# Second layer from the down product to the gates as one flow of work instead of six stages

## The edit

All of these stages become one `Together` of seven Gemms and twenty works, with slots written out by hand. The attention runs its compressed branch last in each head and starts beside `z`; `compress` moves beside it. The convolution starts at the 18th of 24 win2g items and ends in the first merge items; it holds its six halves of banks in pairs, and so do the turns. The squares of the unit vectors, the scaling of the values and the turns are cut into steps. A chunk's first row tile is read out of `acc[0]` in the chunk's last item, for all Gemms under a `Together` but `co`. The inverse's first level is written directly, as unit matrix minus masked lower part, so that six levels of products remain. Two constants are waited for at the start, and one slot list of the first layer is changed.

```diff
@@ class Gemm
+                self.first_out = True
...
-            def out_dve(self, e, n):
+            def out_dve(self, e, n, tiles=range(TT)):
+
                 if self.both_act:
                     return
-                if not self.ea:
+                if not self.ea and 0 in tiles:
                     e.wait_ge(tile0_done, self.c + n + 1)
                     self.ed(e, n, 0)
-                e.wait_ge(item_done, self.b + (n + 1) * self.ipc)
-                self.ed(e, n, 1)
+                if 1 in tiles:
+                    e.wait_ge(item_done, self.b + (n + 1) * self.ipc)
+                    self.ed(e, n, 1)
@@ class Together, run
                         if j == 0 and q:
                             (g0, n0, _) = items[q - 1]
-                            (g0.out_act if k == "act" else g0.out_dve)(e, n0)
+                            (g0.out_act if k == "act" else g0.out_dve)(e, n0, (1,) if g0.first_out else (0, 1))
...
+                        if j == g.ipc - 1 and g.first_out:
+                            (g.out_act if k == "act" else g.out_dve)(e, n, (0,))
                     while done < len(slots) and slots[done] <= q:
                         next(work)
                         done += 1
@@ to_tiles
-                    if i >= B:
+                    if i >= B and not paired:
                         e.wait_ge(tr_out, base + i - B + 1)
+                    if i >= B and paired and i % 2 == 0:
+                        e.wait_ge(tr_out, base + i - B + 2)
...
-                    e.wait_ge(tr_done, base + i + 1)
+                    e.wait_ge(tr_done, base + (i | 1 if paired else i) + 1)
@@ the convolution
         def conv_pe(e):
-            for i in range(24):
-                if i >= 4:
-                    e.wait_ge(v_done, i - 3)
...
+            for p in range(CONV):
+                if p % 2 == 0:
+                    chunk_out(e, win2g, p // 2)
+                if p == 1:
+                    e.wait_ge(s_max, nsa.ub + 3 * N_H)
+                if p >= 3:
+                    e.wait_ge(v_done, 2 * p - 4)
+                for i in (2 * p, 2 * p + 1):
+                    for t in range(TT):
+                        mm = pe_.matmul(conv_bank(i)[:, t * P:(t + 1) * P], pg[:, t, i * P:(i + 1) * P], ident[:],
+                                        start=True, stop=True, is_transpose=True)
                 mm.then_inc(v_tr, 1)
@@ delta
-                for l in range(NL):
+                for l in range(1, NL):
                     for t in range(TT):
                         e.wait_ge(d_c, zl + 2 * l + t + 1)
-                        if l:
-                            e.wait_ge(d_Tc, zl + 2 * (l - 1) + t + 1)
+                        e.wait_ge(d_Tc, zl + 2 * (l - 1) + t + 1)
...
-                for t in range(TT):
-                    dve_.tensor_copy(TM[t], bc(ident[:], 4))
-                    dve_.tensor_copy(TR[t], bc(ident[:], 4))
...
+                    e.drain()
+                    dve_.tensor_tensor(TM[t], LT[t], bc(pair_rows, 4), ALU.mult).then_inc(d_l, 1)
+                    e.drain()
+                    dve_.tensor_tensor(TM[t], bc(ident[:], 4), TM[t], ALU.subtract)
...
+                    dve_.tensor_tensor(TR[t], LT[t], bc(lmask2[:, 0, :], 4), ALU.mult).then_inc(d_c, 1)
+                    level(1, t)
+                    e.drain()
+                    dve_.tensor_tensor(TR[t], bc(ident[:], 4), TR[t], ALU.subtract).then_inc(d_Tc, 1)
@@ the stages
-        stages.append(Together("gdn+merge", [merge], gdn))
+        I_2, I_G = down_b.n * down_b.ipc, down_b.n * down_b.ipc + 36
...
+        def delta_slots(first, later):
+
+            levels = [first + 2 + i // 2 for i in range(2, 2 * NL)]
+            return ([first - later] + [first + 1, first + 2] + levels, [first, first + 1, first + 2] + levels)
+        n0 = I_2 + 29
+        second = Together("second_block", [down_b, win2] + cmp + [z, win2g, merge], works, [
+            along_slots, from_(I_2, 4, 5, 5, 6, 6), ([I_2 + 5], [I_2 + 6]), from_(I_2, 7, 8),
+            (from_(I_2, 7, 8, 9, 11, 12), from_(I_2, 7, 8, 9, 10, 12)), (from_(I_2, 10, 13), from_(I_2, 11, 14)),
+            ([I_2 + 17], [I_2 + 18]), from_(I_2, 18, 19), (from_(I_2, 29, 29, 30), from_(I_2, 29, 30, 31)),
+            (list(range(n0, n0 + 28)), list(range(n0 + 1, n0 + 29))),
+            (from_(I_G, 17, 18, 19, 20, 21, 22, 22, 23, 23, 24, 24, 25, 26),
+             from_(I_G, 18, 19, 20, 21, 22, 23, 23, 24, 24, 25, 25, 26, 27)),
+            (from_(I_G, 21, 23, 24, 25, 26, 28), from_(I_G, 22, 24, 25, 26, 27, 29)),
+            from_(I_G, 27, 28, 29, 30), [I_G + 30],
+            (from_(I_G, 31, 31, 32, 32), from_(I_G, 32, 32, 33, 33)), [I_G + 33],
+            delta_slots(I_G + 34, 1), from_(I_G, 43, 43, 44, 44), delta_slots(I_G + 45, 0),
+            from_(I_G, 54, 54, 55, 55)],
...
+        stages.append(second)
```

More of the change, by code:

```diff
@@ L254, in build, with out_act @@
             both_act = False
-            def out_act(self, e, n):
-                if self.both_act:
+            def out_act(self, e, n, tiles=range(TT)):
+                if self.ea and 0 in tiles:
                     e.wait_ge(tile0_done, self.c + n + 1)
-                    self.ea(e, n, 0)
+                    self.ea(e, n, 0) if self.both_act else self.ea(e, n)
+                if self.both_act and 1 in tiles:
                     e.wait_ge(item_done, self.b + (n + 1) * self.ipc)
                     self.ea(e, n, 1)
-                elif self.ea:
-                    e.wait_ge(tile0_done, self.c + n + 1)
-                    self.ea(e, n)
-            def out_dve(self, e, n):
+            def out_dve(self, e, n, tiles=range(TT)):
                 if self.both_act:
                     return
-                if not self.ea:
+                if not self.ea and 0 in tiles:
                     e.wait_ge(tile0_done, self.c + n + 1)
                     self.ed(e, n, 0)
-                e.wait_ge(item_done, self.b + (n + 1) * self.ipc)
-                self.ed(e, n, 1)
+                if 1 in tiles:
+                    e.wait_ge(item_done, self.b + (n + 1) * self.ipc)
+                    self.ed(e, n, 1)
             def act(self, e):
@@ L536, in build, with to_tiles @@
         tr_groups = [0]
-        def to_tiles(pairs, scale=None, banks=None, per=4, ready=None):
+        def to_tiles(pairs, scale=None, banks=None, per=4, ready=None, paired=False):
             base = tr_groups[0]
@@ L1159, in start_pe @@
         def start_pe(e):
-            got(e, "ident")
+            got(e, "constants", 2)
             mix_turn(0)(e)
@@ L1902, in build @@
         pg = sb("pg", [P, TT, 3072], F32, arg)
+        argc = ExitStack()
+        cw2 = sb("cw2", [P, 24, 4], F32, argc)
+        cmt = sb("cmt", [P, 2, P], F32, argc)
         arn = ExitStack()
+        tt2 = sb("tt2", [P, 16, S], F32, arn)
         p2 = sb("p2", [P, TT, P2_N], F32, arn)
-        tt2 = sb("tt2", [P, 16, S], F32, arn)
         lp2 = sb("lp2", [P, 4 * TOE], F32, arn)
@@ L2091, in turn2 @@
         def turn2(name, chunk, first, tiles):
-            pe, act, dve, parts = to_tiles([
-                ((lambda t, c=first + i * P: p2[:, t, c:c + P]), tt2[:, tile, :]) for i, tile in enumerate(tiles)])
-            def pe_after(e):
-                for t in range(TT):
[L2097 to L2100, removed]
+            return Steps(name, *to_tiles([
+                ((lambda t, c=first + i * P: p2[:, t, c:c + P]), tt2[:, tile, :]) for i, tile in enumerate(tiles)],
+                ready=lambda e, part: chunk_out(e, win2, chunk + part)))
         def bias2(h):
@@ L2111, in nsa_pool @@
         def nsa_pool(e):
-            load(e, "w2c", w2c, t_in["w2c"], after=after_turn2)
-            toeplitz(e, "bias2", bias2, toe2, N_H, {k: (at_end[k], after_turn2) for k in at_end})
+            turned_k = {k: (fenced[k], second.through[k][W_TK]) for k in fenced}
+            toeplitz(e, "bias2", bias2, toe2, N_H, turned_k)
+            load(e, "w2c", w2c, t_in["w2c"])
+        pool_steps.append(nsa_pool)
         pool_steps.append(spill_x)
-        pool_steps.append(nsa_pool)
         flat_hi = oa_hi[:].rearrange("p a b -> p (a b)")
@@ L2157, in build @@
         along, along_slots = along_final()
-        w0 = down_b.n * down_b.ipc
-        stages.append(Together("down_b+win2", [down_b, win2], [
+        small2_works = [
             along, small2, turn2("turn_kv_c", 0, P2_KC, range(8, 12)), Steps("flat", None, flat_act, flat_dve, 2),
[L2161 to L2165, removed]
+            small2b, turn2("turn_q", 1, P2_Q, range(0, 8)), turn2("turn_k", 3, P2_KS, range(12, 16)),
+            Steps("rescale", None, None, rescale_dve, 2)]
         class Compress(Gemm):
@@ L2173, in tile @@
                 return a[:, c:c + P]
+        cmp = []
         for k, name in enumerate(("cmp_k", "cmp_v")):
@@ L2182, in build @@
             g.tiles = range(1, 2)
-            stages.append(g)
```

(147 more changed lines are left out.)

44 lines of the change are left out of this document (22 added, 22 removed).

## The program it belongs to

```python
x = x + conv_ffn(rms_norm(x, norm_ffn), w_up, conv_w, conv_b, w_down)     # its product is down_a, down_b
x = rms_norm(x, norm_final)
h = rms_norm(x, ln1_w);  proj = h @ w_in                                  # win2, z, win2g, merge
o_a = nsa_attention(nsa_q, nsa_kv, nsa_gate, ...)      # three branches a head: compressed, selected, window
qkv = silu(causal_depthwise_conv(gdn_qkv, conv_w))     # 24 tiles of 128 columns, 4 taps
o_b = gated_delta_rule(l2(q), l2(k), v, g, beta)       # needs inverse(eye + lower) of 128 x 128 a head
g_a, g_b = split(sigmoid(merge))
x = x + (g_a * (o_a @ w_pa) + g_b * (o_b @ w_pb)) @ w_o
```

## Where the time went without the edit

| | |
|---|---|
| measured, median of 3 | 3059.9 us |
| profiled execution | 3059.49 us, span 3057.7 us |
| granted TensorE clock, mean | 0.982 |
| PE busy | 2931.6 us (96%) |
| DVE busy | 1633.3 us (53%) |
| ACT busy | 1390.4 us (45%) |
| the chain that ended last | PE 90%, DVE 4%, ACT 2% |

### One profiled run, no edit

One profiled execution on the slowest core, in us unless ns is written; L12 is line 12 of the kernel. 1 busy time (PEld: TensorE's weight loads), 2 busy tenths in 40 slices (PEclk: granted clock), 3 DMA queues, 4 the chain that ended last, 5 costly groups with the idle time before them and its releaser, 6 DMA issues.

```text
span 3057.7 us, 36869 instructions
## 1 busy us (share of the span) xinstructions
PE 2931.6 (96%) x13886; PEld 2408.4 (79%) x13886; DVE 1633.3 (53%) x2171; ACT 1390.4 (45%) x1987; POOL 53.0 (2%) x97
## 2 busy tenths in 40 slices
PE   8999999899999999999999988899999999999998
PEld 6777777688877888777888767787788888888886
DVE  4665555555554555555556655444655444445443
ACT  4445455465643444454544463223344443344443
POOL 1001000000000000000100000000000000000000
PEclk9999999999999999999999997989999999999999
DMA  7445535355545554554754342223655555555553
GB/s 271 143 152 184 179 123 166 123 196 190 178 162 195 193 182 159 185 190 158 276 176 152 111 137 83 100 85 127 233 176 182 182 199 184 190 184 186 180 191 124
DMA packets 78600, 518.89 MB, mean 170 GB/s; under 512 B 9608, under 2 KB 9824, under 8 KB 24208
## 3 DMA queue, kind: packets, MB, share of 16 engines
q1 hardware_dynamic: 71616, 487.73, 46.8%
q0 software_dynamic: 6864, 29.51, 2.8%
HBM read 508.78 MB, written 12.35 MB: 170 GB/s over the span
## 4 chain that ended last, share of the span: by engine, by line
PE 90%; DVE 4%; ACT 2%; issue 1%; DVEq 1%; DMA 1%; ACTq 0%; SPq 0%
PE acc L310 27%; PE acc L312 26%; PE acc L311 26%; DVE w_lo L213 1%; PE wk L852 1%; PE wk L821 1%; PE wk L1794 1%; ACT w_hi L207 1%; PE wk L2461 1%; PE wk L2459 1%; PE wk L553 1%; PE wk L672 1%; PE wk L2452 1%; PE wk L835 1%; PE wk L2435 0%
## 5 line engine op out<-in xcount | busy, mean ns | idle before, releaser
L213 DVE TENSOR_TENSOR w_lo<-w_raw,w_hi 128x1024 fp32r<-128x1024 f32 x968 | 1093.1, 1170 | 993.7 <-ACT w_hi L207 992.9
L207 ACT ACTIVATE w_hi<-w_raw 128x1024 fp32r<-128x1024 f32 x968 | 932.7, 1011 | 1089.9 <-PE acc L312 1068.8
L310 PE MATMUL acc<-w_hi,h_hi 128*128 128x512 f32 (+1 forms) x2336 | 930.6, 398 | 40.9 <-ACT x L2604 18.2
L312 PE MATMUL acc<-w_hi,h_lo 128*128 128x512 f32 (+1 forms) x2336 | 913.0, 391 | 0.0
L311 PE MATMUL acc<-w_lo,h_hi 128*128 128x512 f32 (+1 forms) x2336 | 912.6, 391 | 0.0
L310 PEld LDWEIGHTS acc<-w_hi,h_hi 128*128 128x128 f32 x2336 | 443.1, 190 | 144.1 <-issue 47.4
L312 PEld LDWEIGHTS acc<-w_hi,h_lo 128*128 128x128 f32 x2336 | 442.6, 189 | 93.4
L311 PEld LDWEIGHTS acc<-w_lo,h_hi 128*128 128x128 f32 x2336 | 443.6, 190 | 87.2
L310 PE MATMUL acc<-w_hi,f_hi 128*128 128x512 f32 x856 | 338.2, 395 | 6.5 <-DVE x L368 5.3
L312 PE MATMUL acc<-w_hi,f_lo 128*128 128x512 f32 x856 | 340.4, 398 | 0.0
L311 PE MATMUL acc<-w_lo,f_hi 128*128 128x512 f32 x856 | 337.4, 394 | 0.0
(11 more groups left out here) (415 smaller groups left out, 2377.7 us busy)
## 6 DMA issues: line engine op xcount, KB each, us to landing
w_raw<-in_w_up_a SPq DMA_DIRECT2D x76, 1024.0 KB, 4.8
w_raw<-in_w_up_b SPq DMA_DIRECT2D x72, 1024.0 KB, 4.8
w_raw<-in_w_win SPq DMA_DIRECT2D x68, 1024.0 KB, 4.9
w_raw<-in_w_merge SPq DMA_DIRECT2D x32, 1024.0 KB, 4.9
w_raw<-in_w_down_a SPq DMA_DIRECT2D x32, 1024.0 KB, 4.9
w_raw<-in_w_down_b SPq DMA_DIRECT2D x32, 1024.0 KB, 4.9
w_raw<-in_w_win2g SPq DMA_DIRECT2D x24, 1024.0 KB, 4.9
w_raw<-in_w_down_a SPq DMA_DIRECT2D x24, 768.0 KB, 4.2
```

The costliest lines, as they stand in the source:

```text
L207: act_.activation(w_hi[:, s % SPL, a:b], w_raw[:, s % RAW, a:b], ACT.Copy).then_inc(hi_ready, 1)
L213: dve_.tensor_tensor(w_lo[:, s % SPL, a:b], w_raw[:, s % RAW, a:b], w_hi[:, s % SPL, a:b].bitcast(F32), ALU.subtract).then_inc(lo_ready, 1)
L310: pe_.matmul(o, xh, wh, start=kt == 0, stop=False)
L312: mm = pe_.matmul(o, xl, wh, start=False, stop=kt == K - 1)
```

## Timing with the edit

The edit saved 2.6% of the run time.

The kernel after takes 2981.6 us (median of four runs, 2979.03 to 2986.86), the kernel before 3059.24 us beside it: 77.6 us less, a ratio of 0.974 with a 95% interval of 0.9726 to 0.9755. The profiled execution has a span of 2978.2 us and a mean granted clock of 0.990, where before had 3057.7 us and 0.982.

The account below looks back on a forecast made before the run. TensorE was taken to bound the kernel, 2931.6 of 3057.7 us busy. Waits 28, products 6.5 and clock 6, less 6 for new waits, gave about 35 us back: 3025 us, range 2995 to 3048.

Parts of the forecast that it names:

- The side and the stage: Whole kernel: faster by over 0.3%, chance 0.86; most recoverable time in the convolution's part of the merge stage.
- four lines of waits: Merge stage: TensorE waits 18.2 us for gates, 8.9 and 4.1 at fences, 6.3 at stage borders; about 28 of 37.5 return.
- 100 us of low clock: Convolution, 1750 to 1850 us: granted clock 0.93 and 0.83, worth 12 us; perhaps half returns, 6 us.
- half a level's products: Inverse's first level: 48 products dropped at 0.135 us, 6.5 us, less the one turn of the mask.
- 6 us for new waits: Attention's last heads beside the convolution's first pairs: VectorE load and early read-out waits cost 6 us.
- The read-out: Merge gates: 18.2 us of TensorE waits behind ScalarE's other work; first row tile now read out a piece of work earlier.
- Moving the convolution: Merge stage: fences and convolution spread over win2g and first merge items, part of the 28 us expected back.

## Review

### Why the prediction was wrong

The change took the time from 3059.2 to 2981.6 us, 77.6 us less; forecast were some 35 us, between 12 and 65. The side and the stage were right, and every term of the sum came out too small.

**The main cause of the measured outcome** is that TensorE stands still for less time between the merge items, and so runs at its lower clock for less time behind such pauses: what it waits for is given to ScalarE and VectorE early enough. With the works put back to even slots over the merge items and the gates read out late, and all else of the change kept, the kernel took 3034.2 us (the kernel before 3062.7 beside it); with the early read-out alone added 3012.0 us; with the timetable too it is 2981.6 us. So 52.6 of the 77.6 us are the timetable and the read-out. In the stretch from the first product of `z` to the first of `pa`, 611.1 us long before and 538.9 after, these two steps are worth 48.0 of 72.2 us, and the standstill falls over them from 51.8 to 15.9 us. The other 24.2 us lie between the kernel before and the one with even slots and late read-out. Only 3.0 of them are standstill: the dropped products account for some 9 us, and busy time at the lower clock, 66 us before and 45 there, for some 10 (both estimates, worked out below).

**The step that failed is the list of what can come back.** It held four lines of waits, 100 us of low clock and half a level's products, and took off 6 us for new waits. By the spans of the two profiles, 79.5 us apart:

| term | forecast, us | measured, us |
|---|---|---|
| the four lines of waits, 37.5 us | 28 | 32.7 (4.8 left, all for the gates) |
| all other waits | 6 lost | 12.1 gained |
| clock | 6 | some 18 (estimate) |
| products of the first level | 6.5 | 8.7 |
| busy time not parted | 0 | some 8 |

The four lines were nearly right. The clock and the other waits were most wrong.

**The other waits were put at nothing.** The stretch from `z` to `pa` had 54.8 us of standstill and kept 15.9, so 39.0 us came back there. Left out were 14 waits ahead of a level's first products, together 8.9 us, since each was short; twelve of them, of 0.57 us each, are 6.9 us. These twelve come from the order of two pieces in one slot. Before, the second products of a level and the first ones of the next stood together, and the latter need what VectorE subtracts from the former. This is the order in the kernel before, TensorE's timeline without the merge items (start, duration, line; in brackets the idle time ahead and who ended it; L2452 is a level's first product, L2459 and L2461 the later ones):

```profile
1930.66 1.06 PE L2459 MATMUL wk<-wg 128*128 128x128 f32 x8
1931.55 1.06 PE L2461 MATMUL wk<-wg 128*128 128x128 f32 x8
1932.44 1.06 PE L2452 MATMUL wk<-wg 128*128 128x128 f32 x8
1934.08 1.13 PE L2452 MATMUL wk<-wg 128*128 128x128 f32 x8 [0.58 <-DVE wg L2522]
```

In the kernel after, first and second products of the same level stand together (L2486, then L2493 and L2495), ScalarE's copy of the first row tile is done while TensorE is at the second, and the subtraction has the whole next item for itself:

```profile
1873.44 1.95 PE L2486 MATMUL wk<-wg 128*128 128x128 f32 x16
1875.22 1.12 PE L2493 MATMUL wk<-wg 128*128 128x128 f32 x8
1876.18 1.06 PE L2495 MATMUL wk<-wg 128*128 128x128 f32 x8
```

With the levels' slots alone moved by one step, so that the old order stands again, the kernel took 3002.3 us, 20.7 more, with 11.7 us of pauses: ten of 0.6 us, and two of 3.0 us where the kernel before has 1.0.

**"The first level is 6.5 us": wrong by a count.** It took a product for one row of the trace. A float32 product leaves two: the group of a level's first products went from 224 rows to 192, by 32 rows for 16 products. So 48 products are 96 rows, not 48. With the seven levels put back the kernel took 2995.3 us, 13.7 us more (9.0 by the stretch, 8.7 of it busy time). The Trainium skill says on the page "FP8 and Floating Point Precision", section "TensorE Precision Notes", that true FP32 takes four passes through the array. The trace agrees in time: the eight rows of one such block, four products, begin 0.89 us before the next (1930.66 to 1931.55), which is 0.22 us a product over 128 columns, and a weight product over 512 columns, four times as many, begins every 0.23 us.

**"Some 6 us of the clock": the term most too small.** The prediction read the clock in 100 us of the convolution, and let half return. By busy time alone its two rows give 9 us, not 12, as TensorE stood still for 22.9 of the 100 us. The two delta halves, with 0.90 and 0.91 over 114.6 and 113.6 us, each had as much of it. Further stretches of the kernel before:

```profile
1850.00:1900.00 50.00, 45.23 (x221) 39.81 (x220) 23.34 (x34) 16.71 (x24) 0.67 (x1) 0.80 0.26 82
2000.00:2050.00 50.00, 44.88 (x235) 40.38 (x235) 21.09 (x34) 15.50 (x20) 0.68 (x1) 0.80 0.21 73
```

And of the kernel after, the two with the lowest clock:

```profile
1800.00:1850.00 50.00, 47.86 (x247) 41.20 (x246) 25.48 (x37) 19.82 (x30) 0.67 (x1) 0.90 0.36 120
1900.00:1950.00 50.00, 49.79 (x275) 44.02 (x274) 19.03 (x24) 16.95 (x22) 0.67 (x1) 0.87 0.27 95
```

Summed in steps of 1 us, the stretch from `z` to `pa` has 79 us at the lower of the two levels before and 31 after; TensorE is busy in 66 and 29 of them. Weight products begin every 0.43 us at the lower level and every 0.23 us at the higher, so 0.20 of each 0.43 us of the difference of 38 us is gained, an estimate of some 18 us. Subtraction gives 19 us: busy time in the merge stage fell by 36.9 us, of which putting the seven levels back costs 8.7 and putting the convolution back beside merge 9.0.

Most of this comes from the pauses. From `z` to the first product of `pa` TensorE paused nine times for 2.5 us or more in the kernel before, and within 5 us of the end of each pause the granted clock was at the lower level; in the kernel after there are two such pauses, of 4.83 and 2.51 us. This low clock goes from 45 to 7 us. The rest stands behind products of 8 partitions, 34 us at the lower level before and 24 after. The 64 rows of the score products, 431 ns a row before and 281 after, show less than they seem to: before, they follow these thin products at once and take the low clock; after, a merge item stands between and takes it, with products of 0.63 us. The group in the kernel before:

```profile
L2435 PE MATMUL wk<-tg 128*128 128x128 f32 x64 | 15.1, 431 | 1.6 <-DVE tg L2497 1.6
```

**"6 us of new waits beside the attention": did not come.** `z` and win2g take 223.3 us with the first turns of the convolution in them and 223.7 without; VectorE is busy for 146.9 of 223.3 us there, and TensorE waits 1.3 us for it. Costs of that kind stand in the merge stage: the gates' second tile once waits 4.8 us, behind some 7.5 us of ScalarE's work on the convolution's end, and some 4 us of waits on turns and on the first level are new.

**The read-out: credited to the wrong part.** TensorE's 18.2 us of waiting for the gates were the largest line of waits, and the change reads the gates a piece earlier, so the prediction gave that part the credit. With the gates read out late again, and nothing else, the stretch is 539.1 against 538.9 us. With the even timetable the same edit costs 18.2 us. Two parts of the change remove the same wait; neither's worth can be told from the kernel before alone.

**Moving the convolution:** the prediction placed most of what can come back in the convolution's part. Put back beside merge, in a timetable of its own, the convolution costs 9.4 us (5.1 by the stretch).

What stays open: no run parts the 24.2 us between the kernel before and the one with even slots and late read-out into one flow, finer pieces, pairs of banks and six levels; the early read-out was undone for the gates alone; and in the run with the levels' slots moved the pauses of 0.6 and of 3.0 us came together.

### What to carry to other kernels

When small work runs beside a stream of large products, look at each slot for a pair in which the second piece needs another engine's answer to the first, and put a large item between them; many pauses of half a microsecond add up, and the longest waits can be symptoms of the same lateness. Look for the low clock behind every longer pause and not only in the slices where the page shows it. Price a wait only together with what else removes it: two cures for one wait don't add up. Count an operation's rows in the trace before its duration is multiplied.

### What the runs showed of the hardware

The granted clock falls also where TensorE does not stand still. In the kernel before, from 2000 to 2010 us, it is busy throughout:

```profile
2000.00:2010.00 10.00, 10.00 (x55) 10.00 (x54) 2.08 (x3) 3.17 (x4) 0.00 (x0) 0.57 0.20 85
```

There it runs products of 8 partitions (L2420 and L2421, from 1998.7 us on); it had last waited for another engine ahead of 1979.9 us, for 0.92 us, and the clock was at 1.00 from 1980 to 2000 us. The kernel after does it again from 1940 to 1950 us, at 0.50, behind the same products. Both kernels show it in both delta halves. Standstill is thus not the only way to the low of the two levels (1.2 and 2.4 GHz); that the 8 partitions are the cause was not tested. After the pause of 2.64 us at the end of the merge stage of the kernel before, the first products of `pa` take 0.63 us each in the trace, and later ones 0.39.

A read-out with a change of function costs ScalarE 1.28 us of table load ahead of 0.69 us of work. The Trainium skill, page "ScalarE: Activation LUTs", section "What ACT_TABLE_LOAD costs", gives about 1283 ns; the trace agrees. The page adds some 1380 ns of drain to each switch; here the load at 1770.17 us in the kernel after starts 0.02 us behind the work before it, and the read-out 0.02 us behind the load, so that the switch costs 1.28 us.
